# A bidirectional RWKV-7 scan: unmasked evictions, predicated merges, state sums on TensorE, two key products on GpSimd, a new order of pieces

### What is the reference?

```python
def _wkv7_scan(r, w, k, v, a, b, s0, reverse):
    def step(S, inp):
        r_t, w_t, k_t, v_t, a_t, b_t = inp
        sa = jnp.einsum("bhvk,bhk->bhv", S, a_t)
        S = S * w_t[:, :, None, :] + sa[..., :, None] * b_t[..., None, :] + v_t[..., :, None] * k_t[..., None, :]
        return S, jnp.einsum("bhvk,bhk->bhv", S, r_t)
    ...
# in _rwkv_mixer
    k_dir = heads(k[None] * (1.0 + (iclr - 1.0) * k_a))
    o_f, s_f = _wkv7_scan(r_h, decay_h[0], k_dir[0], v_h, -kk, kk * iclr_h[0], s0_f, False)
    o_b, s_b = _wkv7_scan(r_h, decay_h[1], k_dir[1], v_h, -kk, kk * iclr_h[1], s0_b, True)
    o = o_f + o_b
```

### What was edited?

- The products Y are copied out of PSUM by ScalarE as they are; the mask that VectorE multiplied them by is gone, and the product Z is merged into F by a copy_predicated under that mask instead of an addition.
- The old state is added into the PSUM sum by TensorE (a product with a 64x64 identity) before it is scaled; VectorE then takes all chains of a step in one multiplication with a broadcast decay. GpSimd's product for it, and the tiles Sd and Sfin, are gone.
- The backward cumulative sum is a scan over reversed views, and the sums without the own token are read one token off the sums with it: three VectorE subtractions and one exponential on ScalarE for each direction go; the tokens at the chunk edges are written by GpSimd.
- The products of kk with the rate and of k with the gain, for both directions, go from VectorE to GpSimd, as do the copies of the decays at the chunk ends.
- ORDER is a new list; it is not shown.

```diff
-                def decayed(i, n):
-
-                    for s, d, m, c, q in STEPS[n]:
-                        if not (has_state(s, m) and has_next(s, m)):
-                            continue
-                        if n:
-                            wait(dv_, "S", i, n - 1)
-                        else:
-                            wait(ac_, "S0", i)
-                            wait(dv_, "end", i, 1)
-                        u = unit(d, c)
-                        po_.did(nc.gpsimd.tensor_scalar(Sd[:, q, :], S_at[:, n, q, :], pcd[i % 3][:, u:u + 1], None, MUL), ("Sd", i, n))
-                walk({"Sd": decayed})
+                def ends(j, d):
+
+                    wait(ac_, "exp", j, d)
+                    if j >= 3:
+                        wait(dv_, "S", j - 3, CS - 2)
+                    e1 = chunks(ab[j % 3][:, 1, d, :])
+                    pc = pcd[j % 3]
+                    if d == 0:
+                        po_.did(nc.gpsimd.tensor_copy(pc[:, :, 0], e1[:, 0:CS - 1, C - 1]))
+                        po_.did(nc.gpsimd.tensor_copy(pc[:, 1:3, 2], e1[:, CS:NC, C - 1]), ("end", j, d))
+                    else:
+                        po_.did(nc.gpsimd.tensor_copy(pc[:, :, 1], e1[:, CS - 1:0:-1, 0]))
+                        po_.did(nc.gpsimd.tensor_copy(pc[:, 5:7, 2], e1[:, NC - 1:CS - 1:-1, 0]), ("end", j, d))
+
+                def first_tokens(j):
+
+                    wait(dv_, "took", "spread", j - PREP, 1)
+                    if j >= 3:
+                        wait(pe_, "O", j - 3)
+                    for d, at in enumerate((0, C - 1)):
+                        po_.did(nc.gpsimd.tensor_scalar(chunks(ab[j % 3][:, 0, d, :])[:, :, at], chunks(kk[:, :])[:, :, at], -1.0, None, MUL), ("edge", j))
+
+                def key_rate(j, d):
+                    wait(dv_, "took", "spread", j - PREP, 1)
+                    for h in range(2):
+                        wait(ac_, "took", "lora", j, 1, h)
+                    wait(dv_, "cum", j, d)
+                    po_.did(nc.gpsimd.tensor_tensor(sg[d][:, :], kk[:, :], ic[d][:, :], MUL), ("b0", j, d))
+
+                def key_dir(j, d):
+                    wait(ac_, "ka", j, d)
+                    po.wait_ge(s_l["k"], 16 * (j + 1))
+                    po_.did(nc.gpsimd.tensor_tensor(ic[d][:, :], ic[d][:, :], k[:, :], MUL), ("kd", j, d))
+                walk({"end": ends, "edge": first_tokens, "b0": key_rate, "kd": key_dir})
...
                     for s, d, m, c, q in rest:
+                        if has_next(s, m):
+                            tiles(ps[:, SS, at_chunk(q)], eye2, S_at[:, n, q, :], 0, q == 0, False)
+                    for s, d, m, c, q in rest:
                         last = tiles(ps[:, WU, at_chunk(q)], ab[i % 3][:, 0, d, at_chunk(c)], S_at[:, n, q, :], crossed(c), False, q == rest[-1][4])
...
-                    opened = True
                     for s, d, m, c, q in STEPS[n]:
                         if has_next(s, m):
-                            tiles(ps[:, SS, at_chunk(q)], Kt[i % 2][:, d, PLACE[c], :], V[i % 2][:, PLACE[c], :], crossed(c), opened, False)
-                            opened = False
...
+                            tiles(ps[:, SS, at_chunk(q)], Kt[i % 2][:, d, PLACE[c], :], V[i % 2][:, PLACE[c], :], crossed(c), False, False)
...
+                def take_y(i, lv):
+                    taken(Y[:, :, :], ("Y", i, lv))
...
-                    e1, e3 = ab[j % 3][:, 1, d, :], ab[j % 3][:, 0, d, :]
+                    e1 = ab[j % 3][:, 1, d, :]
                     ac_.did(act(e2[d][:, :], e1, ACT.Exp, scale=DECAY_MAX), ("e2", j, d))
-                    ac_.did(act(e3, e3, ACT.Exp, scale=-DECAY_MAX))
                     wait(ac_, "e2", j, d)
                     ac_.did(act(e1, e1, ACT.Exp, scale=-DECAY_MAX), ("exp", j, d))
...
-                def across(i, lv):
-                    wait(pe_, "Y", i, lv)
-                    src = pair_of(("Y", i, lv), 5 * C).rearrange("p g (c n) -> p g c n", n=C)
-                    dv_.did(tt(grouped(Y[:, :, :]), src, over_groups(between[:, lv, :]), MUL), ("took", "Y", i, lv))
-
                 def joined(i, lv):
                     wait(pe_, "Z", i, lv)
                     src = pair_of(("Z", i, lv), 5 * C).rearrange("p g (c n) -> p g c n", n=C)
-                    dv_.did(tt(grouped(F), grouped(F), src, ADD), ("took", "Z", i, lv))
+                    dv_.did(vec.copy_predicated(grouped(F), over_groups(between_bits[:, lv, :]), src), ("took", "Z", i, lv))
                     dv_.note(("F", i, lv + 1))
...
                 def next_state(i, n):
                     wait(pe_, "S", i, n)
-                    wait(po_, "Sd", i, n)
-                    for s, d, m, c, q in STEPS[n]:
-                        src, keep = ps[:, SS, at_chunk(q)], pcd[i % 3][:, unit(d, c):unit(d, c) + 1]
-                        dst = Sfin[:, d, :] if (s, m) == ("p", 1) else S_at[:, n + 1, q, :]
-                        if has_state(s, m):
-                            dv_.did(stt(dst, src, keep, Sd[:, q, :], MUL, ADD), ("S", i, n))
-                        else:
-                            dv_.did(ts(dst, src, keep, None, MUL), ("S", i, n))
+                    if n == 0:
+                        for d in range(2):
+                            wait(po_, "end", i, d)
+                    w = len(STEPS[n])
+                    src = ps[:, SS, 0:w * C].rearrange("p (q n) -> p q n", n=C)
+                    keep = pcd[i % 3][:, n, 0:w].rearrange("p (q o) -> p q o", o=1).to_broadcast([P, w, C])
+                    dv_.did(tt(S_at[:, n + 1, 0:w, :], src, keep, MUL), ("S", i, n))
...
                 def scan(j, d):
-                    e1, e3 = ab[j % 3][:, 1, d, :], ab[j % 3][:, 0, d, :]
                     for h in range(2):
                         wait(ac_, "took", "lora", j, 0, h)
                     if j >= 3:
                         wait(pe_, "O", j - 3)
-                    dv_.did(vec.tensor_tensor_scan(e1, chunk, sg[d][:, :], 0.0, MUL, ADD), ("cum", j, d))
-                    wait(dv_, "cum", j, d)
-                    if d == 0:
-                        dv_.did(tt(e3, e1, sg[d][:, :], SUB), ("c", j, d))
-                    else:
-                        tot = chunks(e1)[:, :, C - 1:C].to_broadcast([P, NC, C])
-                        dv_.did(tt(chunks(e3), tot, chunks(e1), SUB), ("left", j))
-                        wait(dv_, "left", j)
-                        dv_.did(tt(e1, e3, sg[d][:, :], ADD), ("c", j, d))
+                    way = slice(None, None, -1 if d else 1)
+                    dv_.did(vec.tensor_tensor_scan(ab[j % 3][:, 1, d, way], chunk, sg[d][:, way], 0.0, MUL, ADD), ("cum", j, d))
...
-                def key_rate(j, d):
-                    wait(dv_, "took", "spread", j - PREP, 1)
-                    for h in range(2):
-                        wait(ac_, "took", "lora", j, 1, h)
-                    wait(dv_, "c", j, d)
-                    dv_.did(tt(sg[d][:, :], kk[:, :], ic[d][:, :], MUL), ("b0", j, d))
-
-                def key_dir(j, d):
-                    wait(ac_, "ka", j, d)
-                    v_.wait_ge(s_l["k"], 16 * (j + 1))
-                    dv_.did(tt(ic[d][:, :], ic[d][:, :], k[:, :], MUL), ("kd", j, d))
-                    wait(dv_, "kd", j, d)
+                def key_sum(j, d):
+                    wait(po_, "kd", j, d)
...
+                    own, before = (slice(1, C), slice(0, C - 1)) if d == 0 else (slice(0, C - 1), slice(1, C))
                     wait(ac_, "exp", j, d)
                     wait(dv_, "took", "spread", j - PREP, 1)
-                    end = chunks(e1)[:, :, (C - 1 if d == 0 else 0)]
-                    dv_.did(vec.tensor_copy(pcd[j % 3][:, d * NC:(d + 1) * NC], end), ("end", j, d))
-                    dv_.did(stt(e3, kk[:, :], -1.0, e3, MUL, MUL), ("a", j, d))
+                    dv_.did(stt(chunks(e3)[:, :, own], chunks(kk[:, :])[:, :, own], -1.0, chunks(e1)[:, :, before], MUL, MUL), ("a", j, d))
                     v_.wait_ge(s_l["r"], 16 * (j + 1))
-                    wait(dv_, "end", j, d)
+                    wait(po_, "end", j, d)
+                    wait(dv_, "a", j, d)
                     dv_.did(tt(e1, r[:, :], e1, MUL), ("ar", j, d))
```

More of the change, by code:

```diff
@@ L1818, in rwkv_scan @@
     chosen = T_("chosen").rearrange("p (l n) -> p l n", l=LEVELS)
+    between_bits = T_("between").bitcast(mybir.dt.uint32).rearrange("p (l n) -> p l n", l=LEVELS)
     mk = tab[:, TAB["mk_f"][0]:TAB["mk_b"][1]].rearrange("p (d q n) -> p d q n", d=2, q=2)
@@ L1824, in rwkv_scan @@
     crossed = lambda c: PLACE[c] // 5
-    unit = lambda d, c: d * NC + c
     RING, WU, SS, WIDE = 2, 4, 5, 6
@@ L1832, in rwkv_scan @@
     STEPS = [[(s, d, n - at, cs[n - at], q) for s, d, cs, at, q in CHAINS if 0 <= n - at < len(cs)] for n in range(CS)]
+    END_AT = [next(n + 1 for n, chains in enumerate(STEPS) if ("p", d, 1) in [x[0:3] for x in chains]) for d in range(2)]
     has_state = lambda s, m: not (s == "p" and m == 0)
@@ L1835, in rwkv_scan @@
```

(48 more changed lines are left out.)

### What did one profiled run look like?

One profiled execution on the slowest core, in us unless ns is written; L12 is line 12 of the kernel. 1 busy time (PEld: TensorE's weight loads), 2 busy tenths in 40 slices (PEclk: granted clock), 3 DMA queues, 4 the chain that ended last, 5 costly groups with the idle time before them and its releaser, 6 DMA issues. The chain is left out here.

```text
span 2824.4 us, 72603 instructions
## 1 busy us (share of the span) xinstructions
PE 2554.6 (90%) x33002; PEld 1738.7 (62%) x33002; DVE 1799.1 (64%) x2772; ACT 658.0 (23%) x1202; POOL 442.8 (16%) x548
## 2 busy tenths in 40 slices
PE   6999999989999689999999994788888889988699
PEld 2777777634454343467777773677777777777443
DVE  4656565578999802355544445889998989897101
ACT  3101000112111102210000114445545544552100
POOL 2444444300000001000000000112211211111100
PEclk8999999989999899999999996899999999999699
DMA  5232323511322065323233221011111111110351
GB/s 208 81 109 92 103 94 106 200 45 47 103 75 66 10 229 192 112 88 119 99 121 121 99 81 59 20 42 32 46 36 37 38 40 42 31 45 17 111 196 52
DMA packets 180393, 243.12 MB, mean 86 GB/s; under 512 B 22472, under 2 KB 127256, under 8 KB 178933
## 3 DMA queue, kind: packets, MB, share of 16 engines
q1 hardware_dynamic: 167890, 194.97, 21.4%
q0 software_dynamic: 11552, 43.27, 3.8%
q10 hardware_dynamic: 644, 0.24, 0.0%
HBM read 184.95 MB, written 53.49 MB: 84 GB/s over the span
## 5 line engine op out<-in xcount | busy, mean ns | idle before, releaser
L2030 POOL TENSOR_SCALAR e_Sd<-e_S,e_pcd 128x64 f32<-128x64 f32 x256 | 165.4, 662 | 773.8 <-DVE e_S L108 310.9
L105 PE MATMUL ps<-hT_sum,hS 128*128 128x320 f32 x768 | 217.1, 433 | 0.0
L105 PEld LDWEIGHTS ps<-hT_sum,hS 128*128 128x128 f32 x768 | 143.8, 190 | 55.6
L105 PE MATMUL ps<-m_w,m_y 128*128 128x320 f32 (+1 forms) x496 | 166.4, 491 | 0.0
L105 PE MATMUL ps<-hT,hw 128*128 128x320 f32 x512 | 150.9, 439 | 9.0 <-DVE hT L113 9.0
L105 PE MATMUL ps<-f_w,f_y 128*128 128x512 f32 x320 | 141.1, 604 | 10.5 <-DMA f_y<-scratch_y_d 9.7
L105 PEld LDWEIGHTS ps<-m_w,m_y 128*128 128x128 f32 x496 | 94.6, 193 | 63.7 <-issue 36.3
L105 PEld LDWEIGHTS ps<-hT,hw 128*128 128x128 f32 x512 | 98.9, 193 | 50.4 <-issue 11.0
L1251 POOL DMA_DIRECT2D scratch_rkvz_d<-m_w x64 | 34.6, 541 | 559.6 <-DVE m_w L116 438.2
L105 PEld LDWEIGHTS ps<-f_w,f_y 128*128 128x128 f32 x320 | 61.7, 194 | 89.5 <-issue 77.8
L105 PE MATMUL ps<-m_o,m_y 128*128 128x320 f32 (+2 forms) x416 | 114.8, 433 | 0.0
(11 more groups left out here) (317 smaller groups left out, 5595.1 us busy)
## 6 DMA issues: line engine op xcount, KB each, us to landing
hw<-in_hy_w_in SPq DMA_DIRECT2D x64, 512.0 KB, 5.1
scratch_rkvz_d<-m_w POOLq DMA_DIRECT2D x64, 320.0 KB, 2.7
m_room<-in_ada_w SPq DMA_DIRECT2D x24, 512.0 KB, 6.4
scratch_vx_d<-hot POOLq DMA_DIRECT2D x32, 320.0 KB, 5.2
conv_room<-scratch_vx_d SPq DMA_DIRECT2D x8, 1280.0 KB, 9.1
aw<-in_ada_w SPq DMA_DIRECT2D x8, 1024.0 KB, 17.7
f_w<-in_rw_w_o SPq DMA_DIRECT2D x32, 256.0 KB, 3.9
m_x<-in_rw_w_k SPq DMA_DIRECT2D x6, 1024.0 KB, 5.6
```

The source lines that it names most:

```text
L105: return nc.tensor.matmul(out, lhsT, rhs, start=first, stop=last)
L2030: po_.did(nc.gpsimd.tensor_scalar(Sd[:, q, :], S_at[:, n, q, :], pcd[i % 3][:, u:u + 1], None, MUL), ("Sd", i, n))
```

### How long did it take before?

| | before |
|---|---|
| time, median of three launches | 2832.91 us |
| span of the profiled execution | 2824.4 us |
| TensorE (PE) busy | 2554.6 us, 90% of the span |
| VectorE (DVE) busy | 1799.1 us, 64% |
| ScalarE (ACT) busy | 658.0 us, 23% |
| GpSimd (POOL) busy | 442.8 us, 16% |
| DMA, mean rate over the span | 86 GB/s |

### Faster or slower?

Change in run time: -0.61%.

The changed kernel takes 2818.99 us (median of 4 runs, 2808.61 to 2825.01) against 2835.31 us for the kernel before beside it. The ratio is 0.9939, with a 95% interval from 0.9914 to 0.9964: faster by about 16 us, where the prediction had 2780 us and a range that ends at 2818 us. The profiled execution spans 2806.8 us.

What follows compares the result with a forecast made beforehand. VectorE was taken to set the scan's pace, TensorE to bound it afterwards: 49 us floor plus some 2 us handoffs, 51 us a block instead of 54, about 50 us less over 16 blocks; 2780 us, range 2735 to 2818.

Steps and rivals of the forecast that it cites:

- VectorE's queue sets the pace before: Scan, kernel before: VectorE is fullest at 719.1 of 800 us, working 48.6 of 54 us a block, TensorE 47.3.
- VectorE is relieved of 12.6 us a block, to 36 us: Scan: evictions, key products, subtractions and wider state pieces save VectorE 12.6 us net a block; it no longer bounds.
- ScalarE and GpSimd have room: Scan: ScalarE, at 379 of 800 us, takes five copies; GpSimd's four products, some 6.5 us a block, stay off the path.
- TensorE's 32 added matmuls cost 1.8 us a block: Scan: 32 more small matmuls a block, 64 records at a mean of 28 ns, add 1.8 us on TensorE.
- TensorE's floor is 49 us, its 47.3 us of busy time and the added matmuls, and some 2 us of handoffs come on top: Scan after the change: TensorE becomes the bound, at 51 us a block instead of 54.
- The strongest way to the other side, GpSimd's products and slow predicated copies holding VectorE up: Scan: VectorE's relief is cancelled while TensorE's matmuls add; some 2.5 us more a block, 2870 us; chance of slower 0.10.

### Why was the prediction wrong in its size?

The main cause of the outcome: after the change the delivery of TensorE's instructions sets the pace of the scan. They come in packets of 256, TensorE stands still at the end of a packet until the next has come, and in the scan a packet takes 4.01 us. With VectorE relieved that figure went from 4.19 to 4.01 us, 4% less; the change at the same time adds 64 matmul records to each block of channels, with as many weight loads: 1,742 instead of 1,678, 4% more packets. What is left is 55.0 us a full block becoming 54.6 us, and 16 us in the whole (ratio 0.9939, 0.9914 to 0.9964); in the two profiled executions most of that lies behind the last full block, and why it was gained there is open. That the stops are waits for packets the trace shows directly: all 116 of them in 800 us end 1.19 to 1.60 us after the transfer of an instruction packet.

- *VectorE's queue sets the pace before.* Right for the most part. With 20 instruction packets taken from the kernel before (its transpositions issued as 4 wide products instead of 20 narrow ones) it gained only 9 us, while the same edit gave 61 us in the changed kernel.
- *VectorE is relieved of 12.6 us a block, to 36 us.* Too much, but VectorE did cease to be the limit. In the full blocks it went from 49.7 to 41.3 us, 76% of the time, a relief of 8.4 us. The state pieces took 353 and 290 ns, as estimated. The predicated copy took 878 ns where the addition took 816, and some products on VectorE were stretched beside GpSimd's, as told below; for the rest of the shortfall no single cause was worked out. It hardly mattered: with the five evictions of Y put back on VectorE, 4.1 us a block, the ratio to the kernel before was 0.9937 against 0.9939 for the change.
- *ScalarE and GpSimd have room.* Right. ScalarE went from 379 to 412 us of the 800. The four products on GpSimd took 1.80 and 1.55 us each, 6.7 us a block against the 6.5 predicted, and no operation of GpSimd stands among those that TensorE's idle time ended with.
- *TensorE's 32 added matmuls cost 1.8 us a block.* Nearly right, by luck: with them left out the kernel took 0.0113 of 2827 us less, 32 us or 2.0 us a block. The busy time that it was priced with, 28 ns a record, happens to lie near the 31 ns (4.01 us by 128) that a matmul record with its weight load takes in the stream.
- *TensorE's floor is 49 us, its 47.3 us of busy time and the added matmuls, and some 2 us of handoffs come on top.* This is the step that failed. I took the 7 us a block that TensorE was idle as time that VectorE's relief would give back. The idle time did not shrink: 100.3 us of 800 before, 102.5 us after. The part that ended with VectorE went, from 57.9 to 7.2 us, and stops at packet ends grew in its place, from 30.1 to 88.9 us. My reading is that before, a wait for VectorE and the arrival of the next packet ran side by side, and that taking away the wait laid the arrival bare. With the evictions of Y put back on VectorE the same was seen the other way round: TensorE's waits for VectorE rose to 34.2 us, the stops fell to 65.3, and the idle time stayed at 102.6. A full block is 1,742 matmul records with as many weight loads, 13.6 packets; four in a row that end in such stops took 3.6 to 4.1 us each, 3.9 on average, with TensorE busy for 2.1 to 3.4 of them. 13.6 x 3.9 is 53 us, and not the 49 of the prediction; the measured full block is 54.6. The row that could have told was in the trace of the kernel before: 30.1 us of TensorE's idle time, its largest single item, had "issue" beside it.
- *The strongest way to the other side, GpSimd's products and slow predicated copies holding VectorE up.* Not what happened: VectorE had a quarter of its time free. A predicated copy took 878 ns, 8% longer than the addition and not twice as long.

That the columns which the matmuls stream aren't the limit was shown apart: with half of the moving columns in 300 of the matmuls of a block left out and the instructions kept, the ratio was 0.9920 (0.9891 to 0.9949), against 0.9939 (0.9914 to 0.9964) for the change. That a fixed time of each matmul or weight load isn't the limit follows from the stops alone, in which TensorE does neither.

The packets' times also show where the 4 us go. Where two packets in a row end in such a stop, 80 times in the 800 us, the stops end 3.75 us apart in the middle (median). After a stop the next packet's transfer begins 1.16 us later, takes 1.1 us, and TensorE goes on 1.39 us after its end (the first two are medians); these come to 3.7 us. Why each part takes that long is not shown, and no run here tried to hasten it. The new order of pieces was not run by itself, so its share in the 16 us stays open. TensorE's granted clock in the 800 us was 0.96 before and 0.975 after; no run parts what this did to the pace of a packet, which fell by 4%. The Trainium skill's page "Runtime: NRT & Kernel Launch", in "Instruction fetch mechanics", says that each engine's instructions are refilled in blocks of 16 KiB or 256 instructions, and that the cost of crossing into a new one is mostly hidden. On the size this case's trace agrees (259 and 267 packets for 66,004 and 68,052 records); on the cost it does not: 88.9 us of 800 in the scan of the changed kernel. The Trainium skill's page "Perfetto Trace Analysis", in "Identifying the Most-Contended Engine", holds that matmul busy time is a poor measure of how far TensorE is from its limit. The trace agrees: that figure was 87% both before, when VectorE set the pace, and after.

### What carries over to other kernels?

Before idle time of TensorE is counted as gain, see what ended it: gaps marked "issue", in the middle of a group and 256 records apart, were not given back by a faster neighbour here. In a stream of small matmuls count instructions: 20 narrow products made into 4 wide ones with the same columns gave 61 us here, and half the columns in the same number of instructions gave nothing measurable. An addition moved to TensorE as a product with the identity is paid in instructions (32 us here for 32 matmuls in each of 16 blocks, by the ratios).

### What did the hardware show beside that?

Some of VectorE's groups of products with both inputs in SBUF became slower when GpSimd was given products of its own. In the kernel before, from 1800 to 2600 us:

```profile
...
L116 DVE TENSOR_TENSOR e_M<-e_bn,tab 128x640 f32<-128x640 f32 x74 | 60.7, 821 | 0.6
...
L116 DVE TENSOR_TENSOR e_lb<-e_sg,e_e 128x640 f32<-128x640 f32 x28 | 22.9, 819 | 0.0
...
```

In the kernel after, the same groups took 998 and 1124 ns on average. The trace tells the cases apart: e_M took 820 ns in the 48 instances with no product of GpSimd under way and 1315 ns in the 27 beside one; e_lb 816 ns in 18 and 1677 ns in 10. The group e_M2T, with one input in PSUM, took 824 ns in 49 and 819 ns in the 26 that ran beside one. Groups of two SBUF inputs that never met such a product stayed as they were (e_kd<-e_ic,e_e: 820 and 817 ns). One case in the timeline of the kernel after:

```profile
...
2090.73 3.06 POOL L2048 TENSOR_TENSOR e_sg<-e_kk,e_ic 128x640 f32<-128x640 f32 x2 [42.77 <-DVE e_kk L116]
...
2092.26 2.21 DVE L116 TENSOR_TENSOR e_M<-e_bn,tab 128x640 f32<-128x640 f32 x1
...
2094.40 0.81 DVE L116 TENSOR_TENSOR e_M2T<-ps,tab 128x640 f32<-128x640 f32 x1
...
```

The product e_M began while GpSimd's two products ran (2090.73 to 2093.79), and ended 0.68 us after them, having taken 2.21 us. The Trainium skill's page "SBUF — State Buffer", in "SBUF: two separate sides", says that the two engines share a pair of ports, which the one that comes second has to wait for when VectorE's operation has two SBUF inputs. The trace agrees with it in these rows. That it cost the scan nothing is argued, not run: VectorE had room, and 4.1 us more a block on it changed nothing that could be measured.
